# Three input stages of a two-block model: statistics tile by tile, and the first weight block moved ahead

### Which function is being tuned?

```python
def rms_norm(x, g):
    xf = x.astype(jnp.float32)
    y = xf * lax.rsqrt(jnp.mean(xf * xf, axis=-1, keepdims=True) + NORM_EPS)
    return (y * g.astype(jnp.float32)).astype(x.dtype)
...
# first block, second layer: 1024 x 1536 matrix
u = rms_norm(h, mix_norm_g[i]); proj = u @ at_w_in[j]
...
# end of the first block, start of the second: 1024 x 1952 matrix
x = rms_norm(h, final_norm_g); proj = x @ ab_w_in[0]
...
# second block, second layer: rows come out of a layer norm; 1024 x 5152 matrix
proj = x @ ssd_w_in[0]
```

### What does the change do?

- Statistics: before, ScalarE squares and sums all eight tiles, then takes one root over eight columns, and VectorE one reciprocal. After, each tile has its own square, its own root (128x1) and its own reciprocal. ScalarE's order becomes statistics of tile t, then the hi part of tile t-1. The squares go to a buffer of their own, `junk`.
- First weight block: its load is issued behind the fourth tile's load. In the two normalised stages its hi part on ScalarE stands behind the statistics of the fourth tile; in `phase_ssd_in` it stands ahead of all hi parts of the rows. Its lo part stands ahead of the scaling of the fifth tile on VectorE in `phase_qkv_in`, behind the fourth tile's store on GpSimd in `phase_ab_in`, and where it stood in `phase_ssd_in`.
- The other weight blocks, the transposes, the products, and the load of the gain `g` behind all row tiles in `phase_qkv_in` are left in their order.

```diff
@@ -218,15 +218,17 @@
         self.x = x or P.ring("x", nx or nt, [128, D])
         self.v = P.ring("v", 3, [128, 8, 128])
         self.st = P.sb("st", [128, 3, nt])
+        self.junk = P.sb("junk", [128, D]) if norm else None
         self.gsrc, self.row_gsrc = g, row_g
         self.g = P.sb("g", [128, 8]) if g is not None else None
         self.row_g = P.sb("row_g", [128, D]) if row_g is not None else None
         self.x_in = P.dsems("x_in", len(self.x))
         self.g_in = P.dsem("g_in")
-        self.x_rms, self.x_scaled, self.x_turned = P.sem("x_rms"), P.sem("x_scaled"), P.sem("x_turned")
+        self.x_sq, self.x_rms, self.x_scaled, self.x_turned = P.sem("x_sq"), P.sem("x_rms"), P.sem("x_scaled"), P.sem("x_turned")
         self.v_ready, self.u_hi, self.u_lo = P.sem("v_ready"), P.sem("u_hi"), P.sem("u_lo")
 
-    def load(self, e):
+    def load(self, e, between):
+
         nx = len(self.x)
         if self.row_g is not None:
             e.dma_start(self.row_g[:], row_bc(self.row_gsrc, D)).then_inc(*self.g_in.dma())
@@ -234,30 +236,28 @@
             if t >= nx:
                 e.wait_ge(*self.x_turned.at(2 * (t - nx + 1)))
             e.dma_start(self.x[t % nx][:], self.src[t * 128:(t + 1) * 128, :]).then_inc(*self.x_in[t % nx].dma())
+            if t == 3:
+                between(e)
         if self.g is not None:
             e.dma_start(self.g[:], col(self.gsrc), allow_slow_non_contiguous=True).then_inc(*self.g_in.dma())
 
-    def stats(self, e):
-
-        P, st = self.P, self.st
-        junk = self.v[0][:].rearrange("p k n -> p (k n)")
-        for t in range(self.nt):
-            e.wait_ge(*self.x_in[t].landed(1))
-            if t:
-                e.wait_ge(*P.act.now())
-            e.activation(junk, self.x[t][:], ACT.Square, accum_out=st[:, 0, t:t + 1]).then_inc(*P.act.inc())
-        e.wait_ge(*P.act.now())
-        e.activation(st[:, 1, :], st[:, 0, :], ACT.Sqrt, bias=P.eps6, scale=1.0 / D).then_inc(*self.x_rms.inc())
-
-    def inverse(self, e):
-        e.wait_ge(*self.x_rms.at(1))
-        e.reciprocal(self.st[:, 2, :], self.st[:, 1, :]).then_inc(*self.P.dve.inc())
-        e.wait_ge(*self.P.dve.now())
-        if self.row_g is not None:
-            e.wait_ge(*self.g_in.landed(1))
+    def stats(self, e, t):
+
+        st = self.st
+        e.wait_ge(*self.x_in[t].landed(1))
+        if t:
+            e.wait_ge(*self.x_sq.at(t))
+        e.activation(self.junk[:], self.x[t][:], ACT.Square, accum_out=st[:, 0, t:t + 1]).then_inc(*self.x_sq.inc())
+        e.wait_ge(*self.x_sq.now())
+        e.activation(st[:, 1, t:t + 1], st[:, 0, t:t + 1], ACT.Sqrt, bias=self.P.eps6, scale=1.0 / D).then_inc(*self.x_rms.inc())
 
     def scale(self, e, t):
         x, r = self.x[t][:], self.st[:, 2, t:t + 1]
+        e.wait_ge(*self.x_rms.at(t + 1))
+        e.reciprocal(r, self.st[:, 1, t:t + 1]).then_inc(*self.P.dve.inc())
+        e.wait_ge(*self.P.dve.now())
+        if self.row_g is not None and t == 0:
+            e.wait_ge(*self.g_in.landed(1))
         if self.row_g is not None:
             e.scalar_tensor_tensor(out=x, in0=x, scalar=r, in1=self.row_g[:], op0=ALU.mult, op1=ALU.mult
                                    ).then_inc(*self.x_scaled.inc())
@@ -309,11 +309,13 @@
         for t in range(self.nt):
             self.turn(e, t)
 
-    def vector(self, e):
+    def vector(self, e, between=None):
+
         if self.norm:
-            self.inverse(e)
             self.scale(e, 0)
         for t in range(self.nt):
+            if t == 3 and between is not None:
+                between(e)
             if self.norm and t + 1 < self.nt:
                 self.scale(e, t + 1)
             for k4 in range(2):
@@ -322,11 +324,21 @@
                 self.lo(e, t - 1)
         self.lo(e, self.nt - 1)
 
-    def scalar(self, e):
+    def scalar(self, e, between):
+
+        if not self.norm:
+            between(e)
+        for t in range(self.nt):
+            if self.norm:
+                self.stats(e, t)
+                if t == 3:
+                    between(e)
+                if t:
+                    self.hi(e, t - 1)
+            else:
+                self.hi(e, t)
         if self.norm:
-            self.stats(e)
-        for t in range(self.nt):
-            self.hi(e, t)
+            self.hi(e, self.nt - 1)
 
 
 class Weights:
@@ -2101,8 +2113,8 @@
     r_out = P.dsems("r_out", 4)
 
     def sync(e):
-        tr.load(e)
-        for b in range(3):
+        tr.load(e, lambda e: W.load(e, 0))
+        for b in (1, 2):
             W.load(e, b)
         for i in range(44):
             b, t = i // 8, i % 8
@@ -2137,8 +2149,7 @@
             m.then_inc(*mm.inc())
 
     def vector(e):
-        tr.vector(e)
-        W.lo(e, 0)
+        tr.vector(e, lambda e: W.lo(e, 0))
         for i in range(40):
             if i % 8 == 0:
                 W.lo(e, i // 8 + 1)
@@ -2148,8 +2159,8 @@
             e.tensor_copy(st[i % 4][:, 0:256], P.ps[:, 4 + i % 4, 0:256]).then_inc(*ev_v.inc())
 
     def scalar(e):
-        tr.scalar(e)
-        for b in range(6):
+        tr.scalar(e, lambda e: W.hi(e, 0))
+        for b in range(1, 6):
             W.hi(e, b)
         for i in range(40, 44):
             e.wait_ge(*mm.at(i + 1))
@@ -2432,8 +2443,7 @@
             e.dma_start(dst[:], col(src), allow_slow_non_contiguous=True).then_inc(*c_in.dma())
         e.dma_start(cw[:], conv_w.rearrange("j (k p) -> p j k", p=128), allow_slow_non_contiguous=True
                     ).then_inc(*c_in.dma())
-        tr.load(e)
-        W.load(e, 0)
+        tr.load(e, lambda e: W.load(e, 0))
         W.load(e, 1)
         e.wait_ge(*bd_zero.at(1))
         for i, w in enumerate((wa, wx)):
@@ -2486,8 +2496,7 @@
     def scalar(e):
         e.wait_ge(*lm_neg.at(1))
         softplus_a(P, e, lm[:], tm[:, 0, :]).then_inc(*lm_exp.inc())
-        tr.scalar(e)
-        W.hi(e, 0)
+        tr.scalar(e, lambda e: W.hi(e, 0))
         for f in range(12):
             if f % 2 == 0:
                 W.hi(e, f // 2 + 1)
@@ -2575,7 +2584,8 @@
         for t in range(NT):
             e.wait_ge(*tr.x_scaled.at(t + 1))
             e.dma_start(xD[t * 128:(t + 1) * 128, :], rows[t][:]).then_inc(*xn_out.dma())
-        W.lo(e, 0)
+            if t == 3:
+                W.lo(e, 0)
         for f in range(12):
             if f % 2 == 0:
                 W.lo(e, f // 2 + 1)
@@ -2927,11 +2937,12 @@
     W = Weights(P, [wview(w_in)[:, :, c:c + 256] for c in [*range(0, 5120, 256), 4896]], 8, 256, used)
 
     def sync(e):
-        tr.load(e)
+        tr.load(e, lambda e: W.load(e, 0))
         e.dma_start(cw[:], conv_w.rearrange("j (k p) -> p j k", p=128), allow_slow_non_contiguous=True
                     ).then_inc(*c_in.dma())
         e.dma_start(cb[:], col(conv_b), allow_slow_non_contiguous=True).then_inc(*c_in.dma())
-        W.loads(e)
+        for b in range(1, len(W.srcs)):
+            W.load(e, b)
 
     def tensor(e):
         tr.tensor(e)
```

### What did one profiled run look like?

One profiled execution on the slowest core, in us unless ns is written; L12 is line 12 of the kernel. 1 busy time (PEld: TensorE's weight loads), 2 busy tenths in 40 slices (PEclk: granted clock), 3 DMA queues, 4 the chain that ended last, 5 costly groups with the idle time before them and its releaser, 6 DMA issues. The chain is left out here.

```text
span 4661.2 us, 51341 instructions
## 1 busy us (share of the span) xinstructions
PE 3695.6 (79%) x19934; PEld 3178.2 (68%) x19934; DVE 2757.7 (59%) x3484; ACT 1954.1 (42%) x2904; POOL 891.2 (19%) x583
## 2 busy tenths in 40 slices
PE   7998675757999693997859996895875999956677
PEld 6787564647888593986658885683764998734466
DVE  6454697547777418886367775523754016567744
ACT  4122111425677303886136675324643222245522
POOL 2343122010111002000011110120212322233312
PEclk8999797888999796999879998898997999978889
DMA  4233313347999412001459998211033222144350
GB/s 147 99 112 109 133 68 88 118 175 251 348 354 349 159 64 75 10 11 68 164 187 354 348 352 272 76 65 32 19 133 110 90 86 95 66 129 135 119 206 37
DMA packets 363929, 677.50 MB, mean 145 GB/s; under 512 B 58343, under 2 KB 215271, under 8 KB 358568
## 3 DMA queue, kind: packets, MB, share of 16 engines
q1 hardware_dynamic: 334360, 565.41, 35.2%
q0 software_dynamic: 29328, 108.81, 7.0%
HBM read 551.59 MB, written 122.55 MB: 145 GB/s over the span
## 5 line engine op out<-in xcount | busy, mean ns | idle before, releaser
L1761 DVE TENSOR_TENSOR w_lo<-w_raw,w_hi 128x1536 fp32r<-128x1536 f32 (+1 forms) x344 | 643.2, 1903 | 200.6 <-ACT w_hi L1755 200.2
L1755 ACT ACTIVATE w_hi<-w_raw 128x1536 fp32r<-128x1536 f32 (+1 forms) x352 | 563.9, 1606 | 272.6 <-DMA w_raw<-in_exp_w_down 110.6
L186 PE MATMUL ps<-uT_hi,w_hi 128*128 128x512 f32 (+1 forms) x1008 | 401.9, 399 | 33.5 <-DVE w_lo L433 13.9
L187 PE MATMUL ps<-uT_lo,w_hi 128*128 128x512 f32 (+1 forms) x1008 | 394.8, 392 | 0.0
L188 PE MATMUL ps<-uT_hi,w_lo 128*128 128x512 f32 (+1 forms) x1008 | 394.4, 391 | 0.0
L186 PE MATMUL ps<-w_hi,xT_hi 128*128 128x384 f32 x1024 | 350.6, 342 | 23.4 <-DVE xT_lo L1893 15.9
L188 PE MATMUL ps<-w_hi,xT_lo 128*128 128x384 f32 x1024 | 343.8, 336 | 0.0
L187 PE MATMUL ps<-w_lo,xT_hi 128*128 128x384 f32 x1024 | 343.6, 336 | 0.0
L186 PE MATMUL ps<-w_hi,y_hi 128*128 128x512 f32 x640 | 252.6, 395 | 77.3 <-DVE w_lo L373 77.3
L186 PE MATMUL ps<-w_hi,uT_hi 128*128 128x256 f32 x960 | 272.5, 284 | 22.4 <-POOL w_lo L373 15.6
L187 PE MATMUL ps<-w_lo,uT_hi 128*128 128x256 f32 x960 | 272.3, 284 | 0.0
(11 more groups left out here) (484 smaller groups left out, 9220.9 us busy)
## 6 DMA issues: line engine op xcount, KB each, us to landing
w_raw<-in_exp_w_gate SPq DMA_DIRECT2D x128, 768.0 KB, 8.4
w_raw<-in_exp_w_up SPq DMA_DIRECT2D x128, 768.0 KB, 6.0
w_raw<-in_exp_w_down SPq DMA_DIRECT2D x96, 1024.0 KB, 12.2
w_raw<-in_ssd_w_in SPq DMA_DIRECT2D x21, 1024.0 KB, 5.4
rows<-csD SPq DMA_DIRECT2D x8, 2048.0 KB, 14.3
KD<-kst POOLq DMA_DIRECT2D x12, 1024.0 KB, 4.2
K<-KD SPq DMA_DIRECT2D x12, 1024.0 KB, 4.8
y_raw<-yD SPq DMA_DIRECT2D x24, 512.0 KB, 8.5
```

The source lines that it names most:

```text
L186: e.matmul(out, a.hi, b.hi, start=start, stop=False)
L187: e.matmul(out, a.hi, b.lo, start=False, stop=False)
L1755: e.activation(wsp[n % NSPLIT].hi[:, 0:w], raw[n % NRAW][:, 0:w], ACT.Copy).then_inc(*w_hi.inc())
L1761: e.tensor_tensor(o.lo[:, 0:w], raw[n % NRAW][:, 0:w], o.hi[:, 0:w].bitcast(F32), ALU.subtract).then_inc(*done.inc())
```

### How fast was the old version?

| what | before |
|---|---|
| time, median of three | 4669.4 us |
| the profiled execution's own time | 4663.06 us |
| its span | 4661.2 us |
| granted TensorE clock, mean | 0.899 |
| PE busy | 3695.6 us (79%) |
| DVE busy | 2757.7 us (59%) |
| ACT busy | 1954.1 us (42%) |
| POOL busy | 891.2 us (19%) |
| `phase_qkv_in`: first row load issued, first product | 1562.67 us, 1607.37 us |
| `phase_ab_in`: first row load issued | 2891.13 us |
| `phase_ssd_in`: first row load issued, first product | 3571.36 us, 3605.82 us |

### What was expected?

Products waited for the first weight block's split, and the stages then run on TensorE, so each shift should reach the end. Stage terms +3.7 - 6.1 - 9.6 = -12 us gave 4657 us, range 4649 to 4667.

### Did it help?

About level: a run takes 0.32% less time than it did.

The changed kernel takes 4652.4 us (median of 9 runs, 4644.06 to 4664.4) against 4667.14 us of the kernel before, timed beside it (9 runs, 4662.26 to 4677.86). The ratio is 0.9968 with a 95% interval of 0.9956 to 0.9980: about 15 us, or 0.3%, faster, and clear of no change.

What follows compares the result with a forecast made beforehand.

Steps and rivals of the forecast that it cites:

- 3.7 us later was forecast: First stage: late gain and six loop turns end the transposes near 1611 us instead of 1607.4, 3.7 us later.
- turn in a loop at 4.75 us each: Normalised stages: hi, square, root, reciprocal, handovers, scaling and eviction take about 4.75 us a tile, where VectorE took 3.0.
- The wait for the gain: First stage: 1 MB of weights ahead of the gain moves its landing from 1576.7 to about 1579.5 us.
- single roots would cost no further table loads: ScalarE, normalised stages: roots between squares add no table loads, as the first stage's timeline shows.
- 6.1 us earlier was forecast: Second stage: first eviction ends near 2905 us, turns take 5.3, transposes end near 2937.7; the sum counts -6.1 us.
- slow case: Loop at 6.5 us in both normalised stages, third stage gaining only 3 us: near 4680 us; chance of slower 0.04.
- 9.6 us earlier was forecast: Third stage: no loop; rows wait for weights until near 3582 us, transposes end near 3596, 9.6 us earlier.
- early weights against a loop: All three stages: early weights remove the wait before the products; the new order's loop slows tiles in the normalised stages; -12 us.
- The fear that the loop would turn at 6.5 us: Normalised stages: handovers and GpSimd's early split slow VectorE, adding 10 and 7 us to the first two stages.

### Why was the prediction right, and where its terms missed?

The forecast was 4657 us, 12 us below the starting point, within 4649 to 4667; the measured median is 4652.4 us, at a ratio of 0.9968 (0.9956 to 0.9980).

**The main cause.** TensorE used to begin the products only when the first block of weights had been fetched, rounded and split, and that was done after all rows. The changed kernel does it beside the rows. With the early weight block alone, and one root over all tiles as before, the kernel took 4650.76 us, 0.9975 (0.9964 to 0.9986) of the time before; with the roots per tile alone it took 4672.71 us, 1.0027 (1.0014 to 1.0040) of it (4663.68 us in that series). So the early weights are the gain, and the roots alone, in the order in which they were put, a loss. Put on top of the early weights the roots can't be told from nothing in the whole time, since they cost in one stage and gain in the other: against early weights alone the first product comes 4.8 us later in the first stage and 3.4 us sooner in the second. In both they slow the tiles down by 1.64 us each (4.63 us a tile against 2.99, and 5.17 against 3.53). Against that, single roots let the first tile be evicted 12.9 us sooner in the second stage, but only 4.5 us in the first, where it has to wait for the gain `g`.

**First stage: 3.7 us later was forecast, 3.0 was measured** at the first product (47.70 against 44.70 us after the first load) and 2.1 at the stage's end. The forecast had the tiles turn in a loop at 4.75 us each, and they turned at 4.63. It is a loop over two engines' orders: ScalarE takes the statistics of tile t+2 behind the hi part (the rounded copy) of tile t, the hi part waits for the eviction of tile t from PSUM, and VectorE scales tile t+2 ahead of evicting tile t+1. With all statistics ahead of the first hi part, and roots still one per tile, evictions followed at 3.19 us and the first product came at 38.35 us. The wait for the gain, 4 KB loaded behind all rows, was forecast to end 16.8 us after the first load and ended at 17.3; with the gain loaded first, the first product came at 39.99 us. Each of these two costs is about 8 us in a trace (the 9.4 us of the first include 1.0 us of an earlier gain), and removing either one alone turned the stage's loss into a gain.

That single roots would cost no further table loads held too: the changed kernel has one load of 1.28 us ahead of the first root and none between later squares, copies and roots. The kernel before shows the same at the program's start, where a square follows a root:

```profile
8.91 1.28 ACT L550 ACT_TABLE_LOAD   x1
10.21 0.29 ACT L550 ACTIVATE st<-st,eps 128x1 f32<-128x1 f32 x1
10.41 1.04 ACT L548 ACTIVATE out<-x 128x1024 f32<-128x1024 f32 x1
```

The Trainium skill, "ScalarE: Activation LUTs", section "Table sets: the hidden batching unit", says that cheap functions such as relu and copy appear in every table set as filler, beside one expensive anchor. The trace agrees for the copies, the hi parts, which run between two roots without a load, and shows the same of the squares.

**Second stage: 6.1 us earlier was forecast, 6.2 was measured** (50.65 against 56.81 us), but that the number fits so well is luck, since terms inside missed and cancelled. The first eviction ended 16.5 us after the stage's first load, where about 18 was forecast, and five turns of 5.17 us instead of 5.3 gave another 0.7. Against that, one turn took 7.85 us (from 2923.87 to 2931.72), because VectorE's lo part of a tile (what the rounding left) ran 5.34 us beside GpSimd's split of the weights. The forecast had put this only into its slow case, as GpSimd's split slowing VectorE. With that split made by VectorE, the lo part took 1.21 us and the first product came at 48.91 us.

**Third stage: 9.6 us earlier was forecast for the first product, 7.7 was measured** (26.73 against 34.46 us). This is the term that was mis-sized. The weights landed as forecast, 10.4 us after the first row load, but the first lo part of a tile met GpSimd's split and took 4.75 us instead of 1.21. That is 3.5 us against a miss of 1.9, so the forecast had some slack elsewhere, which wasn't traced. The stage as a whole is nevertheless 9.6 us shorter, exactly the forecast, and that too is luck: a second term was left out, TensorE's clock. Before, TensorE had made no product or transpose for 15.6 us when the products began. In the changed kernel the transposes run up to the products. These are the rows of the 25 us that start 25 us into the stage, before and after (stretch, length, busy of PE, PEld, DVE, ACT and POOL, granted clock, DMA share, GB/s):

```profile
3596.40:3621.40 25.00, 15.59 (x116) 15.59 (x117) 0.00 (x0) 6.63 (x7) 11.22 (x6) 0.73 0.67 214
```

```profile
3602.00:3627.00 25.00, 24.31 (x207) 24.12 (x206) 8.27 (x11) 9.16 (x15) 8.39 (x8) 1.00 0.58 190
```

The row of the kernel with roots per tile alone, which has the old idle time back, is this:

```profile
3598.60:3623.60 25.00, 14.92 (x112) 14.92 (x113) 0.00 (x0) 6.63 (x7) 10.80 (x6) 0.72 0.68 221
```

There 112 matmuls stand against 207. Most of that difference is the 10 us in which no product had begun; the rest is the clock. Full clock (1.00, the 2.4 GHz level) brings a 128x256 matmul every 0.12 us; at the lower level (1.2 GHz) the records before show one every 0.21 us, for some 4 us after the first product. By these figures the 19 matmuls of those 4 us cost about 1.8 us too much (an estimate), and the stages agree: from the first product to the stage's end the two kernels with the idle gap took 470.8 and 470.5 us, the changed kernel, the one with early weights alone and the one with the gain loaded first 468.9 to 469.0, and the one with the split on VectorE 469.8. The clock wasn't full in each of them from the start of that stretch: it shows 0.93 with early weights alone and 0.94 with the gain loaded first.

**The sum.** The forecast of -12 us stands against -13.6 us in the three stages of the two traces (+2.1, -6.1 and -9.6), and about -15 us in the timing. The mechanism of the forecast, early weights against a loop, is the one that the runs show; that its sum lands this close owes something to errors that cancelled. The fear that the loop would turn at 6.5 us in both normalised stages did not come true. What stays open is how much of the 2 us scatter in single stages belongs to the kernels: the third stage's code is the same in the changed kernel and with the early weights alone, and its lengths are 495.60 and 497.39 us.

### What carries over to other kernels?

When the work that is ready last is an operand that depends on nothing (here a block of weights), fetch and prepare it beside the other preparation, and judge the move by which wait ends last ahead of the first product. When a batched step is cut into single ones and woven into another engine's order, follow one tile around both in-order programs: if statistics of tile t+2 stand behind work on tile t, and that work behind an eviction, the pitch is the sum of the whole round (4.63 us here), not the busiest engine's share (about 3.2 us). And look at what the moved load now stands ahead of: with 1 MB of weights ahead of them the 4 KB gain landed 3 us later, and ScalarE waited 3 us for the fifth tile of rows.

### What did the runs show of the hardware that was not expected?

- **GpSimd's split holds VectorE.** An fp32 tensor_tensor of 128x1024 with both inputs in SBUF takes 1.21 us on VectorE. Issued 0.27 us after a GpSimd tensor_tensor of 4.52 us it took 5.34 us, and 0.84 us after one of 4.51 us it took 4.75 us; both ended about 1 us after GpSimd's. So it looks as if it waits for the rest of the other instruction and then runs; the profile shows that wait as busy time of VectorE, not as idle time. The same happened (5.34 us) in the kernels with early weights alone and with the statistics ahead, and it vanished with the split on VectorE. The Trainium skill, "SBUF — State Buffer", section "Who interferes with whom", says that a VectorE instruction with two SBUF inputs contends with a GpSimd instruction that reads SBUF, that the shared port pair is an exclusive lock, and that issue order decides who blocks; this trace agrees, with GpSimd issued first both times. Moving GpSimd's split from a time in which VectorE had little to do to the middle of its busiest stretch is what brought the two together.
- **The third stage's products ran at two rates at the same full clock.** In 150 us of 128x256 products at a granted clock of 1.00 the changed kernel shows the first row, the kernel with the statistics ahead the second:

```profile
3627.00:3777.00 150.00, 150.00 (x1276) 150.00 (x1275) 0.00 (x0) 33.02 (x60) 60.85 (x60) 1.00 0.29 96
```

```profile
3604.50:3754.50 150.00, 150.00 (x1326) 150.00 (x1325) 0.00 (x0) 32.96 (x62) 61.76 (x63) 1.00 0.29 98
```

  That is 1326 matmuls against 1276, 3.9% more, in code that is the same. The kernel before and the four other variants show 1276 in 150 us of their own at 1.00, so the faster trace is the single one. It accounts for most of the 6.8 us by which that stage was shorter there. The cause wasn't looked into, and it is a reason to take single traces for single stages with care: of the 32.3 us that this kernel's stages gained on those before, the timing with its ratio of 0.9961 confirms 11 to 26.
